# A hybrid decoder trunk on one core: the order of work in the FFN leads, and two lead units whose low halves come by adding transfers

**Profile.** The page is one execution under the profiler, slowest core; times in us unless marked ns, Lnnn a source line. Parts: engine busy times, 40 slices in busy tenths (PEclk is TensorE's granted clock), DMA queues, the critical chain, the costliest instruction groups (busy, mean ns, idle before and its releaser), DMA issues.

```text
span 1897.3 us, 37229 instructions
## 1 busy us (share of the span) xinstructions
PE 1856.2 (98%) x15112; PEld 1836.2 (97%) x15112; DVE 1371.5 (72%) x2041; ACT 946.4 (50%) x1363; POOL 215.8 (11%) x261
## 2 busy tenths in 40 slices
PE   6999999999999999999989999999999999999996
PEld 6999999998999999999989999999999999999996
DVE  7866858767688577588678487577785875866775
ACT  6635525545456255355465264354544653634553
POOL 0000000240010000002110000013202100000012
PEclk9999999999999999999999999999999999999998
DMA  5635646522336455454345464563232545635541
GB/s 158 156 99 135 147 112 154 157 80 77 89 89 159 118 139 139 109 151 145 101 101 144 112 147 123 132 176 104 78 90 89 131 126 121 157 112 135 145 136 46
DMA packets 65725, 233.44 MB, mean 123 GB/s; under 512 B 7376, under 2 KB 9712, under 8 KB 65568
## 3 DMA queue, kind: packets, MB, share of 16 engines
q1 hardware_dynamic: 52576, 184.87, 31.1%
q0 software_dynamic: 12992, 46.32, 14.7%
HBM read 228.86 MB, written 2.31 MB: 122 GB/s over the span
## 4 chain that ended last, share of the span: by engine, by line
PE 92%; DVE 6%; ACT 1%; issue 1%; DMA 0%; DVEq 0%; SPq 0%; ACTq 0%
PE main L773 20%; PE main L633 20%; PE main L599 17%; PE main L638 10%; PE aux L633 8%; PE aux L773 6%; PE aux L638 4%; PE aux L863 2%; PE main L678 1%; PE aux L811 1%; DVE rstd_b L1357 1%; PE aux L599 1%; DVE sig L1422 1%; DVE w_lo L1345 1%; PE main L863 1%
## 5 line engine op out<-in xcount | busy, mean ns | idle before, releaser
L959 ACT ACTIVATE w_hi<-raw 128x1024 fp32r<-128x1024 f32 (+1 forms) x184 | 187.4, 1030 | 122.0 <-PE main L773 75.3
L633 PE MATMUL main<-part_hi,w_hi 128*128 128x260 f32 x960 | 241.8, 284 | 0.7 <-ACT w_hi L991 0.7
L633 PE MATMUL main<-part_lo,w_hi 128*128 128x260 f32 x960 | 241.8, 284 | 0.0
L1345 DVE TENSOR_TENSOR w_lo<-raw,w_hi 128x1024 fp32r<-128x1024 f32 (+1 forms) x184 | 221.9, 1207 | 23.0 <-ACT w_hi L959 21.7
L773 PE MATMUL main<-part_hi,w_hi 128*128 128x260 f32 x1080 | 218.1, 283 | 3.1 <-DVE x L1655 3.1
L773 PE MATMUL main<-part_hi,w_lo 128*128 128x260 f32 x1080 | 218.5, 284 | 0.0
L773 PE MATMUL main<-part_lo,w_hi 128*128 128x260 f32 x1080 | 217.7, 283 | 0.0
L553 POOL DMA_DIRECT2D w_lo<-weights_dram x80 | 68.8, 860 | 1138.1 <-ACT w_lo L989 1138.1
L599 PE MATMUL main<-part_hi,w_hi 128*128 128x260 f32 x944 | 193.0, 286 | 4.7 <-DVE tmp L1490 4.7
L1001 ACT ACTIVATE w_hi<-tau 128x1024 fp32r<-128x1024 f32 x80 | 84.9, 1061 | 210.9 <-PE main L638 147.9
L599 PE MATMUL main<-part_hi,w_lo 128*128 128x260 f32 x944 | 190.0, 283 | 0.0
(11 more groups left out here) (250 smaller groups left out, 3987.3 us busy)
## 6 DMA issues: line engine op xcount, KB each, us to landing
raw<-weights_dram SPq DMA_DIRECT2D x344, 512.0 KB, 3.7
w_lo<-weights_dram POOLq DMA_DIRECT2D x80, 512.0 KB, 6.6
x<-x_in_dram SPq DMA_DIRECT2D x4, 520.0 KB, 6.6
y_out<-x SPq DMA_DIRECT2D x8, 260.0 KB, 2.6
mix<-p_in_dram POOLq DMA_DIRECT2D x2, 520.0 KB, 4.2
tau<-ln_dram POOLq DMA_DIRECT2D x2, 512.0 KB, 3.9
tau<-ws_dram POOLq DMA_DIRECT2D x2, 512.0 KB, 6.3
bs<-bs_dram POOLq DMA_DIRECT2D x2, 256.0 KB, 4.6
```

The costliest lines, as they stand in the source:

```text
L633: pe.matmul(ps, hi_w[:, w], xx(k), start=(start and k == 0 and b == 0), stop=False, skip_group_check=True)
L959: act.activation(w_hi[:, s, 0:c], raw[:, s, 0:c], ACT.Copy).then_inc(whi, 1)
L1345: dve.tensor_tensor(w_lo[:, s, 0:c], raw[:, s, 0:c], w_hi[:, s, 0:c], ALU.subtract).then_inc(wlo, 1)
```

**Old kernel.**

| | before |
|---|---|
| median of 3 runs | 1898.31 us (1897.8 to 1898.34) |
| profiled execution | 1899.02 us, span 1897.3 us |
| mean granted TensorE clock | 0.991 |
| TensorE busy | 1856.2 us (98%) |
| VectorE busy | 1371.5 us (72%) |
| ScalarE busy | 946.4 us (50%) |
| GpSimd busy | 215.8 us (11%) |
| chain that ended last | PE 92%, DVE 6%, ACT 1%, issue 1% |

**Reference program.**

```python
def swiglu(x, wg, wu, wd):
    return (jax.nn.silu(x @ wg) * (x @ wu)) @ wd        # 1024 -> 2816 -> 1024

for i in range(DEPTH):                                   # DEPTH = 2
    x = x + 0.5 * swiglu(rms_norm(x, n_ffn1[i]), w_ffn1_gate[i], w_ffn1_up[i], w_ffn1_down[i])
    x = x + hybrid_mix(rms_norm(x, n_mix[i]), ...)       # chunked gate and RG-LRU; needs softplus(-lam)
    x = x + 0.5 * swiglu(rms_norm(x, n_ffn2[i]), w_ffn2_gate[i], w_ffn2_up[i], w_ffn2_down[i])
    x = x + sigmoid(rms_norm(x, n_ple[i]) @ w_pg[i]) * (p[i] @ w_pp[i])
```

**Change tried.** In the leads, `sigma(stat, 2)` or `sigma(stat, 3)` is done after `gate_out(0)` and no longer ahead of the reciprocal; the two hidden tiles get a buffer each (`T(2 + k)`), so that `hidden_out(1)` no longer waits for `hidden_lo(0)`; the tau sums go ahead of `hidden_lo(0)`; and the third and fourth tau blocks are cut (`hi34`, `lo34`) behind the first two (`hi12`, `lo12`). For `stat` 0 the first `gate_cut` goes ahead of the first Silu. In layer 1's first FFN, units n+2 and n+3 get their low halves as the gates do: ScalarE writes the negated and the plain high part (`lead_cut`), GpSimd's queue adds the weight (`lead_low`), and VectorE's 128x1024 subtraction becomes a 128x1 copy that moves the semaphore (`lead_used`). The 25 small steps of the softplus, and the Exp they use, move from the first to the third down unit of the first chunk.

```diff
+            def lead_low(n, b):
+                pool.wait_ge(lead_neg, b + 1)
+                pool.dma_start(w_lo[:, n % SLOTS, :], weights[n, :, :], accum_op=ALU.add).then_inc(lead_lo[b], 16)
...
-                sums(4 * l + 4)
+                if l + 1 < DEPTH:
+                    for o in range(1, XT):
+                        if o == XT - 2:
+                            lead_low((l + 1) * UNITS + 2, 0)
+                        add_square(pool, 4 * l + 4, o)
+                    lead_low((l + 1) * UNITS + 3, 1)
...
                     weights_in(n + 2)
+                    if stat == 4:
+                        pe.wait_ge(lead_lo[0], 16)
...
                     weights_in(n + 3)
+                    if stat == 4:
+                        pe.wait_ge(lead_lo[1], 16)
...
+            def lead_cut(n):
+                act.wait_ge(raw_in[n % SLOTS], 16 * (n // SLOTS + 1))
+                act.wait_ge(unit, n - (SLOTS - 1))
+                act.activation(w_lo[:, n % SLOTS, :], raw[:, n % SLOTS, :], ACT.Copy, scale=-1.0).then_inc(lead_neg, 1)
+                act.activation(w_hi[:, n % SLOTS, :], raw[:, n % SLOTS, :], ACT.Copy).then_inc(whi, 1)
...
             def h_lead(l, G, k):
-                act.activation(hparts(l)[0][:, k, :], T(3), ACT.Copy).then_inc(hhi, 1)
+                act.activation(hparts(l)[0][:, k, :], T(2 + k), ACT.Copy).then_inc(hhi, 1)
...
                         if stat == 0:
                             x21(stat, 1)
+                            ahead(1, S0, S)
                             function(G, ACT.Silu, T(0), T(1))
                             sigma_hi(stat, 1)
                             x21(stat, 2)
-                            ahead(1, S0, S)
...
-                            hi(n + AHEAD, AHEAD)
+                            lead_cut(n + AHEAD)
...
-                        act.wait_ge(unit, n - 1)
-                        hi34(n, S)
...
                     hi12(n, S)
                     if first:
+                        hi34(n, S)
                         act.wait_ge(sx_lo, 2 * KH * (2 * l + which + 1))
...
-                        if l == 0 and which == 0 and c == 0 and j == 0:
+                        if l == 0 and which == 0 and c == 0 and j == 2:
                             act.wait_ge(lamv, 1)
                             act.activation(lt[:, 1, :], lt[:, 0, :], ACT.Exp).then_inc(lama, 1)
...
+                if l + 1 < DEPTH and o == XT - 1:
+                    lead_cut(N + U_PG + o + AHEAD)
...
+            def lead_used(n):
+                dve.wait_ge(whi, n + 1)
+                dve.tensor_copy(small[:, 60:61], eps).then_inc(wlo, 1)
...
                         def hidden_out(k):
-                            if k:
-                                dve.wait_ge(hlo, h + k)
-                            dve.tensor_tensor(halves(T(3)), pair(bank(G + 2 * k + 1)), halves(T(1)),
+                            dve.tensor_tensor(halves(T(2 + k)), pair(bank(G + 2 * k + 1)), halves(T(1)),
...
                         if stat == 0:
                             sigma(stat, 3)
+                            hidden_out(1)
+                            tau1(S0, S)
+                            tau2(S0, S)
+                            sigma_lo(stat, 3)
+                            tau3(S0, S)
+                            tau4(S0, S)
                             hidden_lo(0)
-                            hidden_out(1)
-                            sigma_lo(stat, 3)
-                            sums_ahead()
                         elif which:
...
-                            sigma(stat, 3)
                             rstd(stat)
                             gate_out(0)
+                            sigma(stat, 3)
                             hidden_out(0)
                             gate_out(1)
                             sigma_lo(stat, 3)
+                            ahead(1, S0, S)
+                            ahead(2, S0, S)
                             hidden_lo(0)
-                            sums_ahead()
                             hidden_out(1)
                         else:
-                            lo(n + AHEAD, AHEAD)
+                            lead_used(n + AHEAD)
                             sigma_lo(stat, 0)
                             sigma(stat, 1)
                             sigma_lo(stat, 1)
-                            sigma(stat, 2)
                             rstd(stat)
                             gate_out(0)
+                            sigma(stat, 2)
                             hidden_out(0)
                             gate_out(1)
                             sigma_lo(stat, 2)
                             sigma(stat, 3)
-                            hidden_lo(0)
+                            tau1(S0, S)
+                            tau2(S0, S)
                             hidden_out(1)
                             sigma_lo(stat, 3)
-                            sums_ahead()
+                            tau3(S0, S)
+                            tau4(S0, S)
+                            hidden_lo(0)
...
-                        ahead(3, n, S)
...
                     lo12(n, S)
                     if first:
+                        lo34(n, S)
...
-                        if l == 0 and which == 0 and c == 0 and j == 0:
+                        if l == 0 and which == 0 and c == 0 and j == 2:
                             softplus()
...
-                    lo(N + UNITS + 2, 2)
+                    lead_used(N + UNITS + 2)
```

More of the change, by code:

```diff
@@ L260, in trunk @@
         gate_hi = sem("gate_hi")
+        lead_neg = sem("lead_neg")
+        lead_lo = [sem(f"lead_lo{b}") for b in range(2)]
         gate_lo = [sem(f"gate_lo{b}") for b in range(2)]
@@ L580, in _ @@
                 sums(4 * l + 3)
-                sums(4 * l + 4)
+                if l + 1 < DEPTH:
[4 more added lines that the diff above has]
+                    lead_low((l + 1) * UNITS + 3, 1)
+                else:
+                    sums(4 * l + 4)
             pool.wait_ge(rb_s, 4 * DEPTH + 1)
@@ L1309, in _ @@
                 for o in range(XT if l + 1 < DEPTH else XT - 1):
-                    if l + 1 < DEPTH:
+                    if l + 1 < DEPTH and o == XT - 1:
+                        lead_cut(N + U_PG + o + AHEAD)
+                    elif l + 1 < DEPTH:
                         hi(N + U_PG + o + AHEAD, (o + AHEAD) % 4)
@@ L1503, in hidden_lo @@
                             hi_, lo_ = hparts(l)
[L1504 to L1508, removed]
+                            dve.tensor_tensor(lo_[:, k, :], T(2 + k), hi_[:, k, :], ALU.subtract).then_inc(hlo, 1)
+                        S0 = n + 2 * LEAD
                         if stat == 0:
```

**Forecast.** TensorE, busy 98% of the span, was taken to bound the kernel, so only its waits and low-clock stretches could yield gains. Terms 4.8 + 1.2 + 1.3 + 0.8 = 8.1 us took 1898.3 to 1890.2 us, range 1886.0 to 1895.0.

**After the run.** About level: a run takes 0.49% less time than it did.

| | before | after |
|---|---|---|
| median | 1898.34 us (1897.8 to 1898.74, 5 runs) | 1889.10 us (1887.44 to 1890.72, 5 runs) |
| ratio of after to before | | 0.9951, 95% interval 0.9936 to 0.9965 |
| profiled execution | 1899.02 us, span 1897.3 us | 1887.44 us, span 1885.7 us |
| mean granted TensorE clock | 0.991 | 0.995 |
| TensorE busy | 1856.2 us | 1849.5 us |

The kernel became 9.2 us faster, 0.49%.

A forecast was written before the change was run, and what follows sets the result against it.

The forecast's parts named there:

- The softplus move: Fourth down unit: the 3.1 us TensorE wait goes, and 1.7 us of low granted clock behind it; 4.8 us gained.
- The first lead of layer 0: First layer's opening FFN: a shorter chain to the second-tile products trims the waits; 1.2 us gained.
- The two second FFNs: Reciprocal comes one step earlier, removing the 0.8 us of waits they hold together; 0.8 us gained.
- Layer 1's first FFN: Second layer's opening FFN: shorter chain and earlier reciprocal, less part given back by extra ScalarE passes; 1.3 us gained.
- The adding transfers: Second layer's opening FFN: each one's extra ScalarE pass gives back part of the gain; no separate size given.

**Why the prediction was right.**

The prediction was 1890.2 us, 8.1 us less than before, with a range of 1886 to 1895; measured were 1889.1, 9.2 us less. The direction and the largest term were right by their mechanism. The term for layer 1's first FFN was too small, and the one for layer 0's first FFN came near by another way than was said. The five places that the change reaches gave 10.5 us in the profiled runs; the medians lie 9.2 us apart, and the profiled run of after is the fastest of its five (1887.44 to 1890.72 us). So it is in part luck that the number came this close.

**The softplus move, 4.8 us expected: 4.84 in the traces.** Before, VectorE was busy with 25 tiny steps for 5.4 us while the sum of the second down unit lay ready, and the fourth down unit waited 3.1 us; the clock behind it was 0.57 for 4 us, another 1.7. Two units later the steps fit into the time of a down unit. This is the largest single part. Made alone, it brought 3.5 us in the median (1895.66 against 1899.13 us, ratio 0.9968 to 0.9988, which is 2.3 to 6.1 us). In its profiled run the place itself gained 4.83 us, and TensorE's clock fell behind an old 2.4 us wait elsewhere and took 1.5 us back.

**The first lead of layer 0, 1.2 us expected: 0.94, but not by shorter waits.** The prediction had a shorter chain on VectorE trim the waits at the sigma products, with the wait for the adding transfer mostly moving to the next product. The wait did move: before, the first product that takes a low half by an adding transfer waited 3.73 us for it; after, the transfer is there in time, and a following product waits 3.71 us for VectorE and 1.64 us for its own transfer. The wait at the sigma product fell from 2.13 to 1.32 us, and one of 0.67 us for ScalarE is gone. All waits of the lead together grew from 7.99 to 8.13 us. What was gained is TensorE's busy time, 81.94 in place of 83.03 us for the same 648 matmuls: between that long wait and the sigma product 28 of them ran at half clock before and 12 after, as the others now come ahead of the wait, at full clock. In the other profiled runs with this order the same stretch was 0.5 to 0.9 us shorter than before. That the term came near is luck.

**The two second FFNs, 0.8 us expected: 1.2.** Their waits of 0.4 us for the reciprocal are gone, since one sigma step now follows it. The other 0.4 us are the 48 matmuls behind each, which took 5.96 and 6.01 us before and 5.77 after.

**Layer 1's first FFN, 1.3 us expected: 3.46.** This is the step that missed. Its waits went about as thought: the one for the reciprocal from 2.38 to 1.69 us, the one at the first sigma product from 3.67 to 2.51, together 1.85, of which a new wait of 0.67 us took part back. What was left out is the clock: before, TensorE did the two products behind the second wait at half clock in 5.34 us, after at full clock in 3.13. The clock was charged for the softplus and forgotten here. The order of that lead counts for more when it is tried by itself: put back to the old order, in the kernel without the transfers, the kernel took 6.0 us more (1893.43 against 1887.47 us). 5.7 us of it lie in this lead, 3.0 of waits and 2.7 of clock.

**The adding transfers** were expected to give part back, and did. They spare VectorE two subtractions of 1.22 us, but VectorE then waits 0.73 and 0.68 us for ScalarE in those places. The first costs a second ScalarE pass ahead of the last Sigmoid, and its issue pushes GpSimd's sum onto VectorE's product, which then takes 1.56 in place of 0.70 us. Without both transfers TensorE's wait for the reciprocal was 0.53 us in place of 1.69. In the profiled runs this lead took 180.2 and 180.0 us with both, 179.5 with the second alone and 179.6 with none, though the clock fell in the last two. What that is worth at the end stays open: with the second transfer only the kernel took 1887.7 us, with both 1889.0, and the intervals overlap.

The prediction also put all waits of TensorE before at about 26 us; those that the trace lists come to 28.1. No term rests on it.

So the main cause of the measured 9.2 us is that two idle stretches of TensorE were shortened together with the half clock behind them: the softplus wait (4.8 us in the traces) and layer 1's first lead (3.5 us). Both were tried by runs of their own, the second without the transfers. The 0.9 us of layer 0's first lead and the 1.2 us of the two second FFNs are read from the two traces alone.

**What to carry to other kernels.**

Small serial steps that someone needs only much later belong where the producer has a whole unit of slack, counted from the consumer's semaphore and not from where the code reads well. When a wait of TensorE of some us goes, read the granted clock of the stretch behind it: here it was worth from half of what the wait gave (1.7 beside 3.1 us) to about as much (2.7 beside 3.0 us). Moving work from the second busiest engine pays only if it stood on the chain; look whether the engine was waiting right behind it.

**What was not expected of the hardware.**

- Behind the same 2.38 us wait in the same code the granted clock stayed at 1.00 in the profiled run of before and fell to 0.50 for 3.4 us with the softplus moved. Behind a 2.51 us wait it was 1.00 in the kernel after and 0.74 over 6.6 us in the kernel without the transfers. In the profiled run a part of a gain in one place was given back by this in another. Behind 2.57 us, with the second transfer only, it was 0.68 over 5.4 us. The length of a wait of 2 to 3 us alone did not tell whether the clock would fall; what does stays open.
- A GpSimd sum of two SBUF tiles beside a VectorE product of two SBUF tiles: the product took 1.56 us in place of 0.70, in both profiled runs of the kernel after, and ended 0.6 us behind the sum. The Trainium skill, "SBUF — State Buffer", section "SBUF: two separate sides", says that the port pair which VectorE and GpSimd share is locked for a whole instruction and not split. The trace agrees: the product began 0.58 us after the sum, which ended 0.99 us later; the product then took 0.57 us more, a little less than its 0.70 us alone. The sum took 1.57 us in place of 1.31. In the kernel before, a sum of 1.31 us (from 943.98 us) ran beside a VectorE product that reads one operand from PSUM (from 944.53 us), and that product took its 0.70 us.
